# Expert weights in ten places instead of eight, with the first two pairs of experts fixed and loaded from the scan's end on

## The chip, the cores and the metric

One core of a Trainium2 chip runs the whole program. The metric is the device time of one execution in microseconds, the median of three runs.

## The reference, cut to what matters

The program is three transformer blocks over 512 tokens of width 1024. The first block ends in a mixture of 32 experts; each token goes to the best two of its group.

```python
x = x + gate1 * mixed                       # output projection of the mixers
hffn = _rmsnorm(x, norm_ffn_w) * (1.0 + scale2) + shift2
grp = argmax(softmax(hffn @ wg + bg))       # router: group, then two experts in it
top_logit, top_e = top_k((hffn @ we + be)[group], 2)
gate = pg_top * softmax(top_logit)
...
y[t] = sum over the two experts e of gate * ((silu(h @ w1[e]) * (h @ w3[e])) @ w2[e])
x = x + gate2 * y
```

Each expert has three matrices of 2 MB in float32: w1 (gate), w3 (up) and w2 (down); 96 in all, 201 MB.

## The kernel before, in words

Each engine has a list of functions that it runs in order (`block1_sync`, `block1_pe`, ...); semaphores tie them together. Around the change the order is: the recurrent scan of the gated delta heads (`scan_pe`), its output norm (`gdn_out_pe`), the output projection (`out_pe`), the norm n2, the router (`tokens_pe`, `tokens_act`, `tokens_act2`, `route_dve`), the expert stage (`moe_sync`, `moe_pool`, `moe_pe`, `moe_act`, `moe_dve`), then the second block.

The router ranks the experts by load and puts them in pairs, the heaviest with the lightest. A pair holds up to 128 rows of tokens. Pair 0 is always experts 0 and 1 (`r_bonus`, line 1821, pushes them to the ends of the ranking) with 64 rows each. The next four pairs, N_UNEVEN, split their rows 96 to 32, the rest 64 to 64. Tokens that do not fit give further pairs; `pairs_i` (line 1939) holds their number. `route_dve` writes `table_i` (line 1956), the experts of each pair. The signal `route_done` tells that the rows of each pair are known, `route_table` that the experts are.

For each pair POOL gathers 128 token rows from DRAM (`moe_pool`, line 2029). TensorE does, in the function `pair(i)` (line 2094):

```python
rows_turn(i)            # transposes of the gathered rows
down(i, last)           # transposes of the hidden row of pair i-1, then its down product
into(i, 0, this)        # gate product of pair i
comb(i, range(4))       # adds pair i-1 to its tokens, first half
into(i, 1, this)        # up product of pair i
comb(i, range(4, KD))
```

ScalarE and VectorE do the SiLU, the product of the two halves, the copies of the transposes and the sums into x.

The weights are loaded by SP in `moe_sync`. There are eight places of 16 KB a partition (`moe_w`, line 1958, and `moe_first`, 1967): the four parts of `ring`, which also holds the weights of all other layers; two in A[0:16]; and h with A[38:46], which serve only for pair 1's gates. After the output projection's last tile (line 1983) SP loads five matrices of pair 0, after `tok_out` (the token rows are in DRAM) the sixth, and after `route_done` and `route_table` pair 1's gates into the two extra places. From there each load waits until its place has been used: in the loop (line 2010) the order is up and down of pair i, then gate of pair i+1, and `loads` waits for `moe_upped`, `moe_downed` or `moe_gated` of the pair before.

All of a queue's transfers run on the same 16 DMA engines, and SP issues in program order: a wait in `moe_sync` holds back every load behind it. SP has no other work until the second block's weights (line 2252).

Of the kernel before, what the change touches and what calls it, by code (L numbers as in the profile page):

```python
# [14 lines left out]
ALU = mybir.AluOpType  # L15
# [23 lines left out]
N_UNEVEN = 4  # L39
N_SPILL = (2 * T - N_EXP) // CAP  # L40
# [16 lines left out]
           "rope_rot", "causal_add", "half_lo", "half_hi", "iota", "part")  # L57
# [187 lines left out]
def build(nc, w, out):  # L245
# [3 lines left out]
    with ctx:  # L249
# [47 lines left out]
        A = overlaid("A", [P, 48, T], [48 - PARTS_FROM], PARTS_FROM)  # L297
        square = sb("square", [P, len(SQUARES), P])
# [993 lines left out]
        def gdn_gates_pe(pe):  # L1292
# [7 lines left out]
            for i, half in enumerate(("half_lo", "half_hi")):  # L1300
                mm = pe.matmul(by_half[:, :, i, :], sq(half), g_, start=True, stop=True)
# [403 lines left out]
        route_w = A[:, 32, 0:288].rearrange("p (k n) -> p k n", k=KD)  # L1705
        grp8 = A[:, 33, 0:32]
        gmax8 = A[:, 33, 32:64]
        gidx8 = A[:, 33, 64:96].bitcast(U32)
        emax8 = A[:, 33, 96:128]
        eidx8 = A[:, 33, 128:160].bitcast(U32)  # L1710
        gsel = A[:, 33, 160:176]
        gneg = A[:, 33, 176:192]
        gexp = A[:, 33, 192:208]
        gtop = A[:, 33, 208:212]
        gid = A[:, 33, 212:216]
        eid = A[:, 33, 216:224]
        r1 = A[:, 33, 224:228]
        r2 = A[:, 33, 228:232]
        gates = A[:, 33, 232:240]
        rank = A[:, 33, 240:248]  # L1720
        over = A[:, 33, 248:256]
        slot_of = A[:, 33, 256:264]
        pos = A[:, 33, 264:272]
        up_to = A[:, 33, 272:280]
        tok_id = A[:, 33, 296:300]
        n_spill = A[:, 33, 304:336]
        spill_end = A[:, 33, 336:368]
        spill_start = A[:, 33, 368:400]
        by_rank = lambda i: A[:, 37, 32 * i:32 * i + 32]
        r_bonus, r_key, r_order, r_light, r_fold, r_extra, r_off, r_over, r_place = (by_rank(i) for i in range(9))  # L1730
        of_expert = A[:, 37, 288:384]
        step64 = A[:, 37, 384:392]
        step128 = A[:, 37, 392:417]
        up128 = A[:, 38, 0:P]
        of_token = A[:, 38, P:P + 24]
        wide = A[:, 22:24, :].rearrange("p a n -> p (a n)")
        reached = A[:, 38, 160:360]
        n_pairs = A[:, 33, 400:408]
        pairs_i = A[0:1, 33, 416:417].bitcast(I32)
        last_pair_i = A[0:1, 33, 417:418].bitcast(I32)  # L1740
        logits = A[:, 34, 0:144]
        el = A[:, 34, 144:272]
        ohs = A[:, 34, 272:400]
        ohs_before = A[:, 32, 288:448]
        table_f = A[:, 34, 400:448]
        table_i = A[0:1, 34, 448:496].bitcast(I32)
        oh = A[:, 35, 0:256]
        prod = A[:, 35, 256:512]
        slot_tok = A[:, 36, 0:N_PAIR].bitcast(U32)
        slot_cur = A[:, 36, 64:66].bitcast(U32)  # L1750
        slot_pairs = A[:, 36, 128:128 + 2 * N_PAIR]
        slot_now = A[:, 36, 192:194]
# [3 lines left out]
        logit_rows = A[0:36, 39, :]  # L1756
# [34 lines left out]
        def tokens_act(act):  # L1791
            act.wait_ge(*seen("y_gdn", GH))

            rw = A[:, 32, 0:288].rearrange("p (k n) -> p k n", k=KD)
            act.dma_start(rw[:, :, 0:4], w["router_group_w"].rearrange("(k p) n -> p k n", p=P))\
                .then_inc(sem("route_in"), 16)
            act.dma_start(rw[:, :, 4:36], w["router_expert_w"].rearrange("(k p) n -> p k n", p=P))\
                .then_inc(sem("route_in"), 16)

        def tokens_act2(act):  # L1800
            act.wait_ge(sem("logit_rows"), 1)
            act.activation(logit_rows, bank[5][0:36, :], ACT.Copy).then_inc(sem("logit_rows_here"), 1)
            for i in range(2 * TT):
                if i == 5:
# [3 lines left out]
                act.activation(W(i), bank[6 + i % 2][:], ACT.Copy).then_inc(sem("tok_rows_ready"), 1)  # L1808
            act.wait_ge(sem("tok_rows_ready"), 2 * TT)
            act.dma_start(tok_rows.rearrange("(t p) n -> p t n", p=P),  # L1810
                          A[:, 0:8, :].rearrange("p (t a) n -> p t (a n)", t=TT)).then_inc(sem("tok_out"), 16)
# [3 lines left out]
        def route_dve(dve):  # L1815
            step = ordered(dve, "route_dve")
            iota = square_iota
            dve.tensor_scalar(step64, iota[:, 0:8], float(CAP), None, ALU.mult)
# [3 lines left out]
            for i, far in enumerate((1.0, -1.0)):  # L1822
                dve.memset(r_bonus[:, i:i + 1], far * 2.0 ** 20)
            for t in range(TT):
                step(dve.tensor_scalar(tok_id[:, t:t + 1], part_id[:, 0:1], float(P * t), None, ALU.add))
# [67 lines left out]
            step(dve.tensor_scalar(r_extra, r_fold, 15.0 - N_UNEVEN, CAP / 2.0, ALU.is_gt, ALU.mult))  # L1893
            step(dve.scalar_tensor_tensor(r_extra, r_fold, 15.0, r_extra, ALU.is_lt, ALU.mult))
# [33 lines left out]
            for k in range(2):  # L1928
# [29 lines left out]
        moe_w = lambda s, i: (ring[:, i, :] if s == 0 and i < 3 else  # L1958
                              ring[:, 3, :] if i == 0 else
                              A[:, 8 * (i - 1):8 * i, :].rearrange("p a n -> p (a n)"))  # L1960
        rows_in = A[:, 16:18, :].rearrange("p a n -> p (a n)")
        rows_t = A[:, 20:22, :].rearrange("p a n -> p (a n)")
        moe_y_hi = A[:, 28:30, :].rearrange("p a n -> p (a n)")
# [2248 lines left out]
```

## Time and profile before

| | us |
|---|---|
| median of 3 runs | 3066.44 |
| lowest and highest | 3064.8, 3067.54 |
| span of the profiled execution | 3066.7 |
| expert stage in it: rows of pair 0 turned, down product of pair 15 started | 557.64, 1025.98 |

The profiled execution is given by its span, from the first to the last instruction; it stands 0.3 us above the median. The page shows the span in 40 slices of 76.7 us. In the rows, PE is TensorE, PEld its weight loads, DVE VectorE, ACT ScalarE, POOL GpSimd and SP the engine that issues the loads. An arrow in brackets names what ended the idle time ahead of an instruction. A float32 matmul counts as two instructions.

### The profile page before, as it was taken

Reading aid. Unit: us, or ns where it says so; the run is one execution under the profiler, and the core shown is the slowest. Engines: PE = TensorE matmul, PEld = TensorE weight load, DVE = VectorE, ACT = ScalarE, POOL = GpSimd, SP = SyncE. Lnnn points to the kernel's source line nnn. Section 1 sums busy time; section 2 is a strip of 40 time slices with the busy share of each in tenths; the row PEclk is TensorE's granted clock in tenths of the full one; section 3 lists DMA queues with packets and bytes.
Section 4 is the critical chain, followed back from the end, with each engine's and each line's share of the span. In section 5 each row is a group of like instructions: output and inputs, shape, how many; then the busy total and the mean of one; then the engine's idle time right before and its main releaser. Section 6 shows DMA issues by size and latency. Waiting matters only on the chain.

```text
span 3066.7 us, 37404 instructions
## 1 busy us (share of the span) xinstructions
PE 2841.5 (93%) x15284; PEld 2045.1 (67%) x15284; DVE 1673.3 (55%) x2730; ACT 1018.4 (33%) x1627; POOL 18.8 (1%) x36
## 2 busy tenths in 40 slices
PE   6997888998888899999999999999999978899998
PEld 4874755343434488786567788886877755678887
DVE  6665765332323543439445345556899968453444
ACT  3326233100000332544524322234222265543343
POOL 0000000000000000000000000000000000000000
PEclk9998998999999999999999999999999989999999
DMA  8431003899999722220221345520222210232220
GB/s 295 166 137 56 3 1 156 340 425 427 428 428 427 290 82 79 86 83 29 85 94 63 137 165 193 212 76 28 83 90 83 92 46 28 85 108 93 99 83 28
DMA packets 138179, 453.01 MB, mean 148 GB/s; under 512 B 7216, under 2 KB 10928, under 8 KB 125488
## 3 DMA queue, kind: packets, MB, share of 16 engines
q1 hardware_dynamic: 129968, 434.38, 37.1%
q10 hardware_dynamic: 5760, 8.14, 0.7%
q0 software_dynamic: 2304, 8.39, 0.7%
q8 instruction: 109, 1.79, 0.2%
q14 instruction: 38, 0.31, 0.0%
HBM read 446.70 MB, written 4.19 MB: 147 GB/s over the span
## 4 chain that ended last, share of the span: by engine, by line
PE 74%; DMA 10%; DVE 10%; ACT 3%; issue 2%; SPq 1%; DVEq 0%; ACTq 0%
PE bank L471 17%; PE bank L472 17%; PE bank L473 17%; DMA A<-in_expert_w 9%; PE bank L2065 4%; PE bank L2728 3%; PE bank L1441 1%; PE bank L599 1%; DVE ring_parts L467 1%; PE bank L2085 1%; DMA ring<-in_w_ada 1%; PE bank L3369 1%; PE bank L485 1%; DVE small L3712 0%; PE bank L492 0%
## 5 line engine op out<-in xcount | busy, mean ns | idle before, releaser
L473 PE MATMUL bank<-A_parts,ring_parts 128*128 128x512 f32 (+1 forms) x1008 | 393.8, 391 | 0.0
L467 DVE TENSOR_TENSOR ring_parts<-ring,A_parts 128x1024 fp32r<-128x1024 f32 x200 | 243.8, 1223 | 247.2 <-ACT A_parts L460 247.0
L460 ACT ACTIVATE A_parts<-ring 128x1024 fp32r<-128x1024 f32 x200 | 209.6, 1054 | 446.0 <-PE bank L473 414.8
L471 PE MATMUL bank<-A_parts 128*128 128x512 f32 x728 | 286.1, 393 | 3.4 <-DVE ring_parts L467 3.2
L472 PE MATMUL bank<-A_parts 128*128 128x512 f32 (+2 forms) x736 | 283.0, 385 | 0.0
L471 PE MATMUL bank<-h_parts,A_parts 128*128 128x512 f32 (+1 forms) x704 | 274.9, 390 | 2.3 <-DVE h_parts L2521 2.3
L472 PE MATMUL bank<-h_parts,A_parts 128*128 128x512 f32 x664 | 259.1, 390 | 0.0
L473 PE MATMUL bank<-h_parts,ring_parts 128*128 128x512 f32 x648 | 253.0, 390 | 0.0
L2065 PE MATMUL bank<-ring,A 128*64 128x512 f32 (+1 forms) x960 | 219.0, 594 | 36.4 <-DMA ring<-in_expert_w 23.7
L473 PEld LDWEIGHTS bank<-A_parts,ring_parts 128*128 128x128 f32 (+1 forms) x1008 | 189.4, 188 | 40.5
L472 PE MATMUL bank<-ring_parts 128*128 128x512 f32 x512 | 201.0, 393 | 0.0
L460 ACT ACTIVATE ring_parts<-ring 128x1024 fp32r<-128x1024 f32 x86 | 91.1, 1061 | 296.0 <-PE bank L473 292.2
L2065 PEld LDWEIGHTS bank<-ring,A 128*64 128x64 f32 (+1 forms) x960 | 72.4, 126 | 168.7 <-issue 167.4
L3472 DVE SCALAR_TENSOR_TENSOR A<-A,vecs 128x511 f32<-128x511 f32 (+14 forms) x240 | 176.5, 735 | 7.4
L473 PE MATMUL bank<-ring_parts 128*128 128x512 f32 x448 | 175.8, 392 | 0.0
L471 PE MATMUL bank<-h_parts,ring_parts 128*128 128x512 f32 x416 | 174.4, 419 | 0.0
L471 PEld LDWEIGHTS bank<-A_parts 128*128 128x128 f32 x728 | 136.7, 188 | 33.3 <-DVE ring_parts L467 4.0
L472 PEld LDWEIGHTS bank<-A_parts 128*128 128x128 f32 (+1 forms) x736 | 137.6, 187 | 28.2 <-issue 0.2
L467 DVE TENSOR_TENSOR ring_parts<-ring,ring_parts 128x1024 fp32r<-128x1024 f32 x86 | 105.1, 1224 | 92.5 <-ACT ring_parts L460 91.4
L471 PEld LDWEIGHTS bank<-h_parts,A_parts 128*128 128x128 f32 (+1 forms) x704 | 131.4, 187 | 31.2 <-issue 2.9
L2151 DVE SCALAR_TENSOR_TENSOR x<-bank,mod,x 128x512 f32<-128x512 f32 x128 | 87.7, 744 | 101.5 <-PE bank L2045 100.2
L472 PEld LDWEIGHTS bank<-h_parts,A_parts 128*128 128x128 f32 x664 | 125.1, 188 | 26.0 <-issue 0.5
(673 smaller groups left out, 5205.3 us busy)
## 6 DMA issues: line engine op xcount, KB each, us to landing
ring<-in_expert_w SPq DMA_DIRECT2D x62, 2048.0 KB, 17.4
ring<-in_w_in SPq DMA_DIRECT2D x37, 2048.0 KB, 8.3
A<-in_expert_w SPq DMA_DIRECT2D x33, 2048.0 KB, 21.3
ring<-in_w_ada SPq DMA_DIRECT2D x24, 2048.0 KB, 12.4
ring<-in_w_ff SPq DMA_DIRECT2D x16, 2048.0 KB, 8.2
ring<-in_w_ffn_gate SPq DMA_DIRECT2D x5, 2048.0 KB, 7.8
ring<-in_w_ffn_up SPq DMA_DIRECT2D x5, 2048.0 KB, 7.7
ring<-in_w_o SPq DMA_DIRECT2D x4, 2048.0 KB, 8.2
```

The costliest lines, as they stand in the source:

```text
L460: act.activation(parts(s.shaped(high(s.q % 2))), s.raw(), ACT.Copy).then_inc(sem("split_high"), 1)
L467: eng.tensor_tensor(parts(s.raw()), s.raw(), parts(s.shaped(high(s.q % 2))), ALU.subtract)\
L471: pe.matmul(out, parts(w_high), parts(r_low), start=start, stop=False)
L472: pe.matmul(out, parts(w_high), parts(r_high), start=False, stop=False)
L473: return pe.matmul(out, parts(w_low), parts(r_high), start=False, stop=stop)
L485: pe.matmul(out, parts(w_high[:, k, :]), parts(r_high(k)), start=(k == 0), stop=False)
L599: pe.matmul(bank[4][:], sq("mean"), squares(k % 2), start=(k == 0), stop=(k == KD - 1)).then_inc(sem("norm_summed"), 1)
L1441: mm = pe.matmul(dst[o, at64(j)], s(a)[o, at64(j)], moving, start=True, stop=True)
L2065: mm = pe.matmul(bank[4 + j][own_, :], rows_t[:, k * P + own_.start:k * P + own_.stop], weights(s, j)[:, k * T:(k + 1) * T], start=(k == 0 ...
L2151: dve.scalar_tensor_tensor(X(o), bank[COMB_BANK[o % 4]][:], mod[:, 40 + o:41 + o], X(o), ALU.mult, ALU.add).then_inc(sem("moe_added"), 1)
L2728: mm = pe.matmul(bank[tile % 4][:], ring_tile(g)[:, k, m * P:(m + 1) * P], rhs(k), start=(k == 0), stop=(k == KD - 1))
L3472: ins = dve.scalar_tensor_tensor(y[:, i:T], u[:, 0:T - i], tap, y[:, i:T], ALU.mult, ALU.add)
```

## The change

Ten places: A second set for gate and up is made of `spare`, a new buffer of 16 KB a partition, A[32:40], h and A[40:48]. Pairs with even numbers use the ring for gate and up, odd ones the second set. Down keeps one set, now in A[4:12] and A[24:32]. The router's scratch moves to other parts of A (the diff of these lines is a change of indices and is left out). Experts 2 and 3 become the fixed pair 1; four uneven pairs follow, and the number of pairs is rounded up to an even one, so that the loops run over two pairs at a time. On TensorE pairs 1 to 7 are written out, and the loop begins with pair 8. To make room, three of the nineteen constant squares go (their contents become three columns of another, used by broadcast), and the descriptor scratch shrinks.

```diff
+N_STATIC = 2
 SQUARES = (...
-           "rope_rot", "causal_add", "half_lo", "half_hi", "iota", "part")
+           "rope_rot", "causal_add", "iota")
+        spare = sb("spare", [P, KD * 512])
...
-                mm = pe.matmul(by_half[:, :, i, :], sq(half), g_, start=True, stop=True)
+                mm = pe.matmul(by_half[:, :, i, :], half_col(i).broadcast_to([P, P]), g_, start=True, stop=True)
...
         def route_dve(dve):
+            dve.wait_ge(*norm_at("n2", "scaled", KD))
...
-            for i, far in enumerate((1.0, -1.0)):
+            for i, far in enumerate((2.0, -2.0, 1.0, -1.0)):
                 dve.memset(r_bonus[:, i:i + 1], far * 2.0 ** 20)
...
-            step(dve.tensor_scalar(n_pairs, iota[:, 0:8], 2.0, None, ALU.mult))
+            step(dve.tensor_scalar(n_pairs, iota[:, 0:8], 4.0, None, ALU.mult))
...
-            step(dve.tensor_scalar(pairs_i, rank[0:1, 0:1], float(N_EXP // 2), None, ALU.add))
-            step(dve.tensor_scalar(last_pair_i, rank[0:1, 0:1], float(N_EXP // 2 - 1), None, ALU.add))
+            step(dve.tensor_scalar(pairs_i, rank[0:1, 0:1], 2.0, float(N_EXP // 2), ALU.mult, ALU.add))
+            step(dve.tensor_scalar(halves_i, rank[0:1, 0:1], float(N_EXP // 4), None, ALU.add))
+            step(dve.tensor_scalar(halves_less_i, rank[0:1, 0:1], float(N_EXP // 4 - 1), None, ALU.add))
...
+        GATE_W = ((ring[:, 0, :], ring[:, 1, :]), (spare[:, :], flat(A[:, 32:40, :])))
+        UP_W = ((ring[:, 2, :], ring[:, 3, :]), (flat(h[:, :, :]), flat(A[:, 40:48, :])))
+        DOWN_W = (flat(A[:, 4:12, :]), flat(A[:, 24:32, :]))
...
         def moe_sync(sp):
+            sp.wait_ge(*seen("scan_out", 2 * GN))
+            load_into(0, 1, 0, mats[0][2])
+            load_down(0, mats[2][0])
+            sp.wait_ge(*seen("y_gdn", GH))
+            load_down(1, mats[2][1])
+            load_into(0, 1, 1, mats[0][3])
             sp.wait_ge(sem("tile_ready"), L["out"][-1].first_tile + 4)
-            for s, j in ((0, 0), (1, 0), (0, 1), (0, 2), (1, 2)):
-                load(j, s, mats[j][s])
-            sp.wait_ge(sem("tok_out"), 16)
-            load(1, 1, mats[1][1])
-            sp.wait_ge(*seen("route_done", 1))
-            last = sp.value_load(last_pair_i, min_val=N_EXP // 2 - 1, max_val=N_PAIR - 1)
+            for j in range(2):
+                for s in range(2):
+                    load_into(j, 0, s, mats[j][s])
+            sp.wait_ge(*seen("tok_turned", 2 * TT))
+            load_into(1, 1, 0, mats[1][2])
+            less = halves(sp, less=True)
             sp.wait_ge(sem("route_table"), 1)
+            load_into(1, 1, 1, mats[1][3])
...
+            def intos(odd, es, after):
+                for j in range(2):
+                    sp.wait_ge(sem(f"moe_{('gated', 'upped')[j]}"), after)
+                    for s in range(2):
+                        load_into(j, odd, s, matrix(j, es[s]))
+            def downs(es, after):
+                sp.wait_ge(sem("moe_downed"), after)
+                for s in range(2):
+                    load_down(s, matrix(2, es[s]))
-            es = experts(1)
-            for s in range(2):
-                sp.dma_start(moe_first(s), matrix(0, es[s])).then_inc(sem(f"moe_first{s}"), 16)
-            loads(0, experts(2), 1)
-            loads(1, es, 1)
-            loads(2, es, 1)
-            with sp.Fori(2, last) as i:
-                es = experts(i)
-                loads(1, es, i)
-                loads(2, es, i)
-                loads(0, experts(i + 1), i + 1)
-            es = experts(last)
-            loads(1, es, last)
-            loads(2, es, last)
+            intos(0, experts(4), 1)
+            sp.wait_ge(sem("moe_downed"), 1)
+            for s in range(2):
+                load_down(s, mats[2][2 + s])
+            intos(1, experts(6), 2)
+            downs(experts(4), 2)
+            with sp.Fori(1, less) as k:
+                for odd in range(2):
+                    intos(odd, experts(4 * k + 4 + 2 * odd), 2 * k + 1 + odd)
+                    downs(experts(4 * k + 2 + 2 * odd), 2 * k + 1 + odd)
+            downs(experts(4 * less + 2), 2 * less + 1)
...
         def moe_pe(pe):
...
-            pair(1, EVEN, UNEVEN, weights=lambda s, j: moe_first(s), loaded=lambda s: (sem(f"moe_first{s}"), 16))
-            with pe.Fori(2, N_UNEVEN + 1) as i:
-                pair(i, UNEVEN, UNEVEN)
-            pair(N_UNEVEN + 1, UNEVEN, EVEN)
-            with pe.Fori(N_UNEVEN + 2, n) as i:
-                pair(i, EVEN, EVEN)
+            shares = [EVEN] * N_STATIC + [UNEVEN] * N_UNEVEN + [EVEN] * 2
+            for i in range(1, len(shares)):
+                pair(i, i % 2, i // 2, shares[i - 1], shares[i])
+            with pe.Fori(len(shares) // 2, halves(pe)) as k:
+                for odd in range(2):
+                    pair(2 * k + odd, odd, k, EVEN, EVEN)
             down(n, EVEN)
             comb(n, range(KD))
...
         def moe_dve(dve):
+            dve.wait_ge(sem("tok_out"), 16)
...
-    nc = bacc.Bacc("TRN2", target_bir_lowering=False, num_devices=1)
+    nc = bacc.Bacc("TRN2", target_bir_lowering=False, num_devices=1, dynamic_dma_scratch_size=2048)
```

Here `load_into(j, odd, s, src)` loads into GATE_W (j = 0) or UP_W (j = 1) and `load_down(s, src)` into DOWN_W; each place has its own semaphore. `halves(eng)` reads half the number of pairs into a register of that engine.

## Rows read from the trace of the kernel before

**Rows 1.** The page's 40 slices: busy tenths of the DMA engines, and GB/s.

```profile
DMA  8431003899999722220221345520222210232220
GB/s 295 166 137 56 3 1 156 340 425 427 428 428 427 290 82 79 86 83 29 85 94 63 137 165 193 212 76 28 83 90 83 92 46 28 85 108 93 99 83 28
```

**Rows 2.** Chain that ended last, expert stage: start us, us, what.

```profile
592.79 7.07 PE bank L2065 x64
...
620.22 7.00 PE bank L2065 x64
...
862.53 7.10 PE bank L2065 x32
870.33 22.72 DMA A<-in_expert_w
893.18 7.10 PE bank L2065 x32
...
1014.52 7.10 PE bank L2065 x32
...
1025.98 7.10 PE bank L2085 x32
```

**Rows 3.** TensorE's timeline, a step in mid-stage and the end: start us, us, what.

```profile
874.04 0.61 PE L2085 MATMUL bank<-ring,A 128*64 128x512 f32 x1 [0.97 <-DVE A L2132]
...
883.08 7.09 PE L2065 MATMUL bank<-ring,A 128*64 128x512 f32 x32 [1.95 <-DMA ring<-in_expert_w]
...
1035.87 0.79 PE L2044 MATMUL bank<-A_parts 128*128 128x512 f32 x1 [2.80 <-DVE A_parts L2144]
...
1042.49 7.03 PE L2201 MATMUL bank<-x,A 128*128 128x512 f32 x16
```

**Rows 4.** DMA issues from 380 to 1070 us: count, KB each, median us to landing.

```profile
ring<-in_expert_w SPq DMA_DIRECT2D x62, 2048.0 KB, 17.4
A<-in_expert_w SPq DMA_DIRECT2D x33, 2048.0 KB, 21.3
...
tok_rows<-A ACTq DMA_DIRECT2D x1, 2048.0 KB, 11.2
...
A<-tok_rows,A POOLq DMA_INDIRECT x16, 10.9
```

**Rows 5.** SP's timeline: first load after the table, first load after gate 0.

```profile
556.77 0.35 SPq L2006 DMA_DIRECT2D h<-in_expert_w  x1
...
567.14 7.05 SPq L1981 DMA_DIRECT2D ring<-in_expert_w  x3
```

**Rows 6.** Landing times: load issued at 557.31, load issued at 1004.17, all of L1981.

```profile
DMA to landing us min/median/max: 14.0/14.0/14.0
...
DMA to landing us min/median/max: 20.0/20.0/20.0
...
DMA to landing us min/median/max: 7.4/18.4/26.4
```

**Rows 7.** Start of the kernel: one window (last columns clock, DMA, GB/s), and one issue.

```profile
25.00:30.00 5.00, 5.00 (x9) 1.84 (x8) 4.79 (x7) 2.19 (x5) 0.00 (x0) 1.00 1.05 387
...
square<-in_squares ACTq DMA_DIRECT2D x1, 1216.0 KB, 6.6
```

**Rows 8.** Router and first gather, timelines of TensorE, POOL and VectorE.

```profile
512.49 8.95 PE L1763 MATMUL bank<-h,A 128*36 128x512 f32 x16 [3.17 <-ACT h L687]
...
557.64 1.05 PE L2053 MATMUL bank<-square,A 128*128 128x128 f32 x8
...
552.20 1.19 POOL L2029 DMA_INDIRECT A<-tok_rows,A  x1 [0.87 <-POOL A L2025]
...
522.67 0.17 DVE L1830 TENSOR_TENSOR A<-bank,rows 128x16 f32<-128x16 f32 x1 [5.30 <-PE bank L1769]
...
549.48 0.21 DVE L1942 COPY A<-bank 128x48 f32<-128x48 f32 x1 [0.81 <-PE bank L1788]
```

**Rows 9.** Window at the end of the expert stage; last columns: granted clock, DMA, GB/s.

```profile
1036.00:1038.00 2.00, 2.00 (x5) 1.61 (x6) 0.75 (x1) 0.03 (x1) 0.00 (x0) 0.50 0.97 279
```

More of the change, by code:

```diff
@@ L1299, in gdn_gates_pe @@
                 pe.matmul(by_block(32)[:, :, 4 * d:4 * d + 4], sq(STR[1 - d]), g4, start=True, stop=True)
-            for i, half in enumerate(("half_lo", "half_hi")):
-                mm = pe.matmul(by_half[:, :, i, :], sq(half), g_, start=True, stop=True)
+            for i in range(2):
+                mm = pe.matmul(by_half[:, :, i, :], half_col(i).broadcast_to([P, P]), g_, start=True, stop=True)
             mm.then_inc(signal("gate_sums"), 1)
@@ new lines, in build @@
+        gidx8 = A[:, 44, 64:96].bitcast(U32)
+        emax8 = A[:, 44, 96:128]
+        eidx8 = A[:, 44, 128:160].bitcast(U32)
+        gsel = A[:, 44, 160:176]
+        gneg = A[:, 44, 176:192]
+        gexp = A[:, 44, 192:208]
+        gtop = A[:, 44, 208:212]
+        gid = A[:, 44, 212:216]
+        eid = A[:, 44, 216:224]
+        r1 = A[:, 44, 224:228]
+        r2 = A[:, 44, 228:232]
+        gates = A[:, 44, 232:240]
+        rank = A[:, 44, 240:248]
+        over = A[:, 44, 248:256]
+        slot_of = A[:, 44, 256:264]
@@ new lines, in build @@
+        up128 = A[:, 46, 0:P]
+        of_token = A[:, 46, P:P + 24]
+        wide = A[:, 0:2, :].rearrange("p a n -> p (a n)")
+        reached = A[:, 46, 160:360]
+        n_pairs = A[:, 44, 400:408]
+        pairs_i = A[0:1, 22, 416:417].bitcast(I32)
+        halves_i = A[0:1, 22, 417:418].bitcast(I32)
+        halves_less_i = A[0:1, 22, 418:419].bitcast(I32)
+        logits = A[:, 47, 0:144]
+        el = A[:, 47, 144:272]
+        ohs = A[:, 47, 272:400]
+        ohs_before = A[:, 20, 288:448]
@@ L2054, in rows_turn, with into @@
                 mm.then_inc(sem("moe_rows_turned"), 1)
-            def into(i, j, shares, weights=moe_w, loaded=None):
+            def into(i, j, odd, nth, shares):
                 if j == 0:
@@ L2061, in into @@
                 for s in range(2):
[L2062 removed]
+                    pe.wait_ge(sem(f"moe_w{j}{s}{odd}"), 16 * nth + 16)
                 for k in range(KD):
@@ L2065, in into @@
                         mm = pe.matmul(bank[4 + j][own_, :], rows_t[:, k * P + own_.start:k * P + own_.stop],
-                                       weights(s, j)[:, k * T:(k + 1) * T], start=(k == 0), stop=(k == KD - 1))
+                                       into_w(j, odd)[s][:, k * T:(k + 1) * T], start=(k == 0), stop=(k == KD - 1))
                 mm.then_inc(sem(("moe_gated", "moe_upped")[j]), 1)
@@ L2080, in down @@
                     pe.wait_ge(sem(f"moe_w2{s}"), 16 * i)
-                wt = [moe_w(s, 2).rearrange("p (f n) -> p f n", f=4) for s in range(2)]
+                wt = [DOWN_W[s].rearrange("p (f n) -> p f n", f=4) for s in range(2)]
                 for h_ in range(2):
@@ L2090, in moe_pe, with pair @@
             rows_turn(0)
-            into(0, 0, EVEN, loaded=lambda s: (sem(f"moe_w0{s}"), 16))
-            into(0, 1, EVEN)
-            def pair(i, last, this, **first):
+            for j in range(2):
+                into(0, j, 0, 0, EVEN)
+            def pair(i, odd, nth, last, this):
                 rows_turn(i)
                 down(i, last)
-                into(i, 0, this, **first)
+                into(i, 0, odd, nth, this)
                 comb(i, range(4))
-                into(i, 1, this)
+                into(i, 1, odd, nth, this)
                 comb(i, range(4, KD))
-            pair(1, EVEN, UNEVEN, weights=lambda s, j: moe_first(s), loaded=lambda s: (sem(f"moe_first{s}"), 16))
-            with pe.Fori(2, N_UNEVEN + 1) as i:
-                pair(i, UNEVEN, UNEVEN)
-            pair(N_UNEVEN + 1, UNEVEN, EVEN)
-            with pe.Fori(N_UNEVEN + 2, n) as i:
-                pair(i, EVEN, EVEN)
+            shares = [EVEN] * N_STATIC + [UNEVEN] * N_UNEVEN + [EVEN] * 2
[4 more added lines that the diff above has]
+                    pair(2 * k + odd, odd, k, EVEN, EVEN)
             down(n, EVEN)
```

127 lines of the change are left out of this document (51 added, 76 removed).

## Prediction

> Notation: G, U and D with a number are the two gate, two up and two down matrices of that expert pair. "Down 15" is TensorE's 32 matmuls with D15, which close the last pair.
>
> **What bounds the kernel now.** I read the slices first [rows 1]. The DMA digit is 9 from slice 9 to 13, at 425 to 428 GB/s, and slices 5 and 6 (307 to 460 us) move 3 and 1 GB/s: a full queue stands behind an empty one.
>
> Next, the chain of waits [rows 2]. In the second half of the expert stage it alternates between a wait for in_expert_w and the 32 matmuls of an up product, every 893.18 - 862.53 = 30.65 us, which is 5.107 us for each of a pair's six matrices (with one gather of rows). Between 592.79 and 620.22 the chain has only TensorE in it: the same step without a wait for weights takes 27.4 us. So each pair has 3.2 us of slack on TensorE, and DMA sets the end. The end is the last such step: up 15 starts at 1014.52 when its matrix has landed, down 15 at 1025.98, 11.5 us later.
>
> The timeline of TensorE shows where the slack is spent today [rows 3]: 1.95 us before the gate product and the rest before the up product, apart from 0.97 us before the down product, which is the copy of the hidden row and not DMA.
>
> The list of transfers has 62 + 33 matrices [rows 4], and one more goes to h [rows 5]: 96, so 16 pairs.
>
> **What the change does, and its sum.** Before, six matrices are asked for ahead of the table (lines 1984 to 1987), and the other 90 go from 556.77 us on [rows 5]. After, nine are loaded by the end of the router and the tenth (second half of U1) starts when the table is known, at about 556. The four new early loads fall into the empty stretch and the out projection behind it. But the next load, G2, has to wait until gate 0 has been used; today's loads of that pair's gates are released by the same event, at 567.14 [rows 5]. A single matrix lands in 7.4 us at best [rows 6], the tenth so near 564: the queue is empty for some 3 us and restarts at 567.14. There are 86 matrices to go, in the order in which SP issues them: G2 U2 D1 G3 U3 D2 ... G15 U15 D14 D15. Before, it was U and D of a pair and G of the next.
>
> This order decides. D14 comes behind U15, so TensorE has G15 and U15 lying ready and waits for D14; then it still owes down 14, gate 15, combine, up 15, combine, hidden row, down 15: a whole step of 27.4 us, where today 11.5 us follow the last wait. Step by step:
> - Restart. The two matrices that start on an idle queue at 556.77 are in 557.31 + 14.0 - 556.77 = 14.5 us after the first issue [rows 5, 6]; the quickest single landing and one more at the even pace would be 7.4 + 5.1 = 12.5 us. I take 14.5, because there too the gather of the next rows has just been issued. G2 is in at 581.6.
> - Through D14 there are 14 x 6 - 2 = 82 more, at 5.107 us: 418.8 us. The whole stage before, from 557.31 + 14.0 = 571.3 to the last landing at 1004.17 + 20.0 [rows 6], took 452.9 us for 88, 5.147 each, or 422.1 for 82. I take the even pace, because a deeper queue removes hesitations. D14 lands at 1000.5 (ends 998.4 and 1003.7).
> - TensorE from there: 0.1 to see the landing (893.18 against 870.33 + 22.72 in the chain, [rows 2]) and 27.4 us. Down 15 starts at 1028.0 instead of 1025.98: **+2.0 us** (-0.1 to +5.2).
> - D15 is released when down 14 ends, 7.1 us after D14, at 1007.7; with 14.5 us it lands at 1022.2, 5.8 us before it is needed. So this wait costs nothing; a transfer of over 20 us would.
> - The queue never runs dry in between. D of the next pair is released 7.1 us after D lands, with four matrices (20.4 us) still in the queue; G and U are released earlier still. D1 lands at 581.6 + 20.4 = 602.0; down 1 comes 11.5 us after up 1, which starts at 592.79 today, so it isn't wanted before 604.3. D2 lands at 632.7 and is wanted at 631.7: TensorE's first wait.
> - Start of the kernel. The chain begins with a wait for w_ada behind a full queue at 387 GB/s, in which the squares lie [rows 7]; three of nineteen go, 192 KB of 1216: **-0.5 us** (0 to -0.5).
>
> The Trainium skill, page "DMA: Bandwidth & Descriptors", section "Anatomy of one DMA — SWDGE (gpsimd) path", puts a transfer at about 2.0 us plus its bytes at 436 GB/s (fitted for GpSimd's queue). By that the two matrices of the restart would land in 11.6 us, and the sum would be 2.9 us lower; the rows' 14.5 us decide.
>
> At nothing, with their cover: the router's weights now share the queue with two matrices, but are issued at the out projection's start and first used at 512.49 [rows 8], over 40 us later; if they came later than that, all behind would move by the delay. The token rows' write (11.2 us [rows 4]) again shares the queue with five matrices in all, and POOL's first gather wants it only at 552.20 [rows 8]. Two memsets and the wait for n2 stand ahead of 5.30 us in which VectorE waits for logits, the third integer conversion ahead of 0.81 us in which it waits for the slots [rows 8]; its new wait for the token rows lies behind the table. SP has nothing behind its new waits but expert loads. TensorE's second register load, which no row isolates, falls in a pair with 3.2 us of slack. The out projection, which now has traffic beside it, needn't slow down: 32 matmuls take 7.10 us at 893.18 under a full queue and at 1025.98 beside an empty one [rows 2]. Two broadcast operands in a gate sum are two small matmuls.
>
> Sum: 2.0 - 0.5 = **+1.5 us**. The profiled span is 3066.7 us, 0.3 above the median of the three runs, 3066.44; so 3067.9, **3068**. The bounds of the terms give 3065.8 to 3071.6. A measurement of this kernel can tell about 0.2%, 6.1 us, from no change.
>
> **Rivals.**
>
> *The clock falls before the last downs.* Today the slack lies in pieces; after, it is one wait before down, 0.97 + 3.2 = 4.2 us. At the end of the stage TensorE stands idle for 2.80 us, and the granted clock then reads 0.50, the 1.2 GHz level [rows 3, 9]; after 1.95 us of idling the gate product still takes 7.09 us, as at full clock [rows 3]. The combine matmuls behind the fall take 1042.49 - 1035.87 = 6.6 us [rows 3], so up to half, 3.3 us, is lost. In mid-stage that is about what the next pair's slack pays back, so falls would come in every second pair, and only one at D14 shows: 3068 + 3.3 = 3071.2, with the bounds 3069.1 to 3074.9. Whether 14 is such a pair hangs on whether the idling before D2 (0.97 + 1.0 = 2.0 us) already drops it; the rows leave open what lies between 1.95 and 2.80. The Trainium skill, page "TensorE: Matmul & The Clock Gate", section "HAM oscillation — how this bites in real kernels", says that a loop which waits for a transfer at every tile can lose the clock at every tile; by that rule D14 loses it too, and this trace agrees only for 2.80 us.
>
> *The end follows the last landing.* If TensorE were not behind at the end, down 15 would start with D15's landing: 567.14 + 14.5 + 84 x 5.107 = 1010.6, 15.4 us earlier; 3051 with the start. For it: four early loads more, and a chain that is now DMA. Against: D14 stands behind U15 in SP's order, and 27.4 us of TensorE follow it. It needs D14 about 17 us earlier than the pace allows, or an overlap that I overlook.
>
> *The gathers get slow (slower).* The descriptor scratch shrinks to 2048 bytes, which no row here shows. Place: gather 0, which lies on the path from 552.20 to 557.64 [rows 8] and shifts gate 0, G2 and all behind it one for one. It decides from 4.7 us later on, where the total passes 3072.6; at twice its time, 3068 + 5.4 = 3073.4. In mid-stage a gather (10.9 us median [rows 4]) has a step of 27.4 us to hide in, so it costs there only beyond twice its time. Against: POOL spends 1.19 us on issuing one [rows 8], and one is in flight at a time.
>
> *It doesn't do what it says.* A second pair fixed as experts 2 and 3, and pairs counted in twos, could add pairs: two cost 61 us, 3129. By the reference's routing of these inputs experts 0 to 3 get 38, 49, 48 and 54 tokens (64 fit), the four heaviest others 88, 82, 78 and 67 (96 fit), their partners 8 at most (32 fit): 16 pairs still.
>
> **How the numbers follow.** Forecast 0.47 (within 0.2%), clock 0.33 (of which 0.09 over the bound), last landing 0.11 (faster), gathers 0.08 and more pairs 0.01 (slower). Faster 0.11, same 0.47 + 0.24 = 0.71, slower 0.09 + 0.08 + 0.01 = 0.18. The range takes in the forecast and the clock with their bounds, and below them the spread of the three runs (1.6 us under the median): 3064 to 3075; the last landing and slow gathers at their worst are left out.
>
> **What would show it.** Right: four loads between the scan's end and the out projection's; an empty queue from about 564 to 567; from pair 3 on, TensorE waiting for weights only before down, about 3 us; D14 within 2 us of 1000.5 and down 15 at 1028, with D15 already there. For the clock: 0.5 in windows behind those waits. Wrong: waits before gate or up, a pair step of other than 30.65 us, 18 rounds, or rows of pair 0 there only after 560.

## The result, and the profile after

The kernel after the change takes 3079.62 us (median of 5 runs, 3078.16 to 3080.26), beside 3066.44 us (3064.8 to 3070.76, also 5 runs) for the kernel before in the same comparison: 1.0038 times as long, 95% interval 1.0028 to 1.0049. A second, later comparison gave 3078.15 beside 3069.14 us, 1.0026 (1.0016 to 1.0035). So the change costs 9 to 13 us where the forecast had +1.5, and the result lies above the range.

The profiled execution after has a span of 3076.1 us and took 3078.16 us. First the chain that ended last, expert stage (start us, us, what); it answers to [rows 2].

```profile
550.63 8.37 PE bank L592 x12
559.00 0.90 PE bank L2079 x8
...
561.05 13.95 PE bank L2091 x64
...
633.96 8.80 PE bank L2111 x64
...
643.45 21.02 DMA A<-in_expert_w
...
982.11 21.02 DMA A<-in_expert_w
...
1003.26 8.78 PE bank L2111 x32
1012.05 6.87 PE bank L2091 x32
...
1020.96 7.04 PE bank L2091 x32
...
1032.36 7.10 PE bank L2111 x32
```

L2111 is the down product, L2091 gate and up. The wait for weights now stands ahead of down. When D14 is there, at 1003.26, a whole step of TensorE still follows: down 14, gate 15, up 15, down 15. Before, the last wait was ahead of up 15 and 11.5 us followed it. The second thing to see is the length of the down products behind a wait: of the thirteen that waited for weights, eleven took 8.78 to 8.80 us, one (at 725.85) 9.51 and one (at 695.20) 7.11; the last one, which did not wait for weights, took 7.10.

TensorE's waits from 560 to 1040 us say the same (line, releaser: us in total, times, longest):

```profile
PE bank L2111 <- DMA A<-in_expert_w: 35.6, 13, 4.3
PE bank L2111 <- DVE A L2159: 3.4, 3, 1.9
PE bank L2091 <- ACT A L2200: 1.2, 1, 1.2
```

No gate or up product (L2091) waits for weights any more. Next the windows around D14's landing and at the end of the stage. Behind the window stand its length, the busy time of TensorE, its weight loads, VectorE, ScalarE and GpSimd with the number of instructions, and in the last three columns granted clock, share of the DMA engines and GB/s. The last row is the combine behind down 15 and answers to [rows 9].

```profile
998.00:999.00 1.00, 1.00 (x6) 0.79 (x6) 1.00 (x3) 0.00 (x0) 0.00 (x0) 1.00 0.85 360
999.00:1000.00 1.00, 1.00 (x10) 0.96 (x9) 1.00 (x2) 0.00 (x0) 0.00 (x0) 1.00 0.58 246
1000.00:1001.00 1.00, 0.74 (x7) 0.55 (x5) 0.99 (x3) 0.70 (x2) 0.00 (x0) 1.00 0.39 164
1001.00:1002.00 1.00, 0.00 (x0) 0.00 (x0) 0.96 (x3) 0.38 (x1) 0.00 (x0) 1.00 0.19 82
1002.00:1003.00 1.00, 0.00 (x0) 0.00 (x0) 0.07 (x1) 0.00 (x0) 0.00 (x0) 1.00 0.04 16
...
1003.00:1007.00 4.00, 3.73 (x10) 1.34 (x12) 0.00 (x0) 0.00 (x0) 0.00 (x0) 0.60 0.00 0
...
1042.00:1044.00 2.00, 1.76 (x8) 1.46 (x9) 0.95 (x3) 0.14 (x1) 0.00 (x0) 1.00 1.01 247
```

D14's engines don't finish together: their share falls from 0.85 to 0.04 over five microseconds, and the wait lasts until the slowest is through. TensorE stands still in the meantime, and the granted clock then falls to 0.60 on the mean of the next four microseconds. Ahead of the combine at the end TensorE idles 2.80 us in both kernels (from 1039.44 to 1042.24 in this one); before had a clock of 0.50 behind it, here it is 1.00.

SP's timeline has the loads where the diff puts them (start us, us, engine, line); it answers to [rows 5].

```profile
446.27 0.34 SPq L1994 DMA_DIRECT2D spare<-in_expert_w  x1
...
506.76 2.04 SPq L1994 DMA_DIRECT2D ring<-in_expert_w  x4
...
555.19 0.33 SPq L1994 DMA_DIRECT2D A<-in_expert_w  x1
568.34 0.87 SPq L1994 DMA_DIRECT2D ring<-in_expert_w  x2
```

### The profile page after: what moved, and what is told of

It reads as the page before. It is cut to its first block, busy times and chain, and to the rows that moved or that the text cites. A ratio compares the mean times of both kernels' runs of the same rounds, so it can differ in the third digit from the quotient of the medians.

```text
span 3076.1 us, 37324 instructions
## 1 busy us (share of the span) xinstructions
PE 2862.1 (93%) x15284; PEld 2044.9 (66%) x15284; DVE 1673.4 (54%) x2733; ACT 1018.5 (33%) x1627; POOL 18.8 (1%) x36
## 4 chain that ended last, share of the span: by engine, by line
PE 71%; DVE 12%; DMA 10%; ACT 3%; issue 2%; SPq 1%; DVEq 0%; ACTq 0%
PE bank L473 16%; PE bank L475 16%; PE bank L474 16%; DMA A<-in_expert_w 9%; PE bank L2111 4%; PE bank L2756 3%; DVE A L3500 2%; DVE ring_parts L469 2%; PE bank L2091 1%; PE bank L1443 1%; PE bank L601 1%; DMA ring<-in_w_ada 1%; PE bank L3397 1%; PE bank L487 1%; DVE small L3740 1%
## 5 line engine op out<-in xcount | busy, mean ns | idle before, releaser
L2111 PE MATMUL bank<-A 128*64 128x512 f32 (+1 forms) x640 | 134.4, 686 | 39.0 <-DMA A<-in_expert_w 35.6
L475 PEld LDWEIGHTS bank<-h_parts,ring_parts 128*128 128x128 f32 x648 | 122.1, 188 | 25.8
```

Of the source, the lines that this page charges most:

```text
L475: return pe.matmul(out, parts(w_low), parts(r_high), start=False, stop=stop)
L2111: mm = pe.matmul(bank[h_][own_, :], hid_t[:, f * P + own_.start:f * P + own_.stop], wt[s][:, f, h_ * T:(h_ + 1) * T], start=(f == 0), stop ...
```

## The experiments

All are edits of the kernel after, except where "before" is named. The stage is the time from the start of gate 0 to that of down 15 in the run's own chain of waits; "behind" is the rest, the span less the start of down 15. The ratio is to the kernel before, run beside it. Stage and "behind" are of one execution each, the median is of 5 to 12. Apart from the first one, the comparisons ran on four chips, on which the kernel before has medians of 3068.33 to 3069.22 us. Its second profile comes with a median of 3067.03 from 11 runs, 2.1 under its 3069.14 beside them, so a difference of 2 us between two medians says little.

| kernel | median us | ratio (95%) | stage | behind |
|---|---|---|---|---|
| before, first profile | 3066.44 | | 466.1 | 2040.7 |
| before, second profile | 3067.03 | 0.9996 (0.9987 to 1.0005) | 467.3 | 2037.3 |
| after, first profile | 3079.62 | 1.0038 (1.0028 to 1.0049) | 471.3 | 2043.7 |
| after, second profile | 3078.15 | 1.0026 (1.0016 to 1.0035) | 471.6 | 2041.5 |
| gate, down, up in SP's loop | 3068.97 | 1.0001 (0.9992 to 1.0010) | 463.4 | 2044.7 |
| order of need | 3062.42 | 0.9977 (0.9968 to 0.9986) | 459.1 | 2041.7 |
| filler in the waits | 3071.38 | 1.0009 (1.0000 to 1.0018) | 470.2 | 2040.1 |
| gate, down, up and filler | 3062.84 | 0.9982 (0.9974 to 0.9991) | 460.5 | 2040.7 |
| rows of gather 0 first | 3076.78 | 1.0024 (1.0015 to 1.0034) | 472.6 | 2045.6 |
| filler in pairs 3 to 7 | 3072.77 | 1.0017 (1.0008 to 1.0026) | 469.8 | 2038.0 |
| filler in pairs 8 to 15 | 3076.80 | 1.0026 (1.0017 to 1.0035) | 469.6 | 2045.2 |
| before, with filler | 3073.51 | 1.0018 (1.0009 to 1.0027) | 468.6 | 2042.7 |
| 4 matmuls ahead of gate 0 | 3078.55 | 1.0029 (1.0019 to 1.0039) | 472.6 | 2045.4 |
| 8 matmuls ahead of gate 0 | 3081.87 | 1.0038 (1.0025 to 1.0050) | 472.4 | 2045.7 |

**Is it the order of the tail?** SP hands out the down matrices between gate and up.

```diff
+            def one(j, odd, es, after):
...
                 for odd in range(2):
-                    intos(odd, experts(4 * k + 4 + 2 * odd), 2 * k + 1 + odd)
+                    es = experts(4 * k + 4 + 2 * odd)
+                    one(0, odd, es, 2 * k + 1 + odd)
                     downs(experts(4 * k + 2 + 2 * odd), 2 * k + 1 + odd)
+                    one(1, odd, es, 2 * k + 1 + odd)
```

> SyncE hands out gate, down, up instead of gate, up, down in the loop: the down matrices of pair i+1 go into the queue between the gate and the up matrices of pair i+2. Theory (the tail order is the loss: every matrix of pair 15 is in the queue ahead of the down matrices of pair 14, so 24.5 us of TensorE work is left when those land): they land two matrices (10.2 us) earlier, down 14 is released at about 993 instead of 1003.3, down 15 starts at about 1022 instead of 1032.4, and the time is about 10 us under the kernel after the change, about 3070. Rival (the queue's pace in the loop is the loss, not its order): the waits stay where they are and the time stays within 2 us of 3079.6.

Its chain at the end of the stage:

```profile
972.87 21.14 DMA A<-in_expert_w
994.14 8.71 PE bank L2118 x32
1002.86 6.87 PE bank L2098 x32
1011.76 7.02 PE bank L2098 x32
1023.15 7.10 PE bank L2118 x32
```

Down 14 starts at 994.14 instead of 1003.26, down 15 at 1023.15 instead of 1032.36, 9.2 us earlier, and the median is that of the kernel before. The order is a cause; the rival, the pace in the loop, falls as the main one. The clock still falls: 8.71 us for down 14.

**The order of need.** Pairs 4 to 7 in that order, and from pair 8 on gate, up, down of one pair.

```diff
+            for i in range(4, 8):
+                es = experts(2 * i)
+                one(0, i % 2, es, i - 1)
+                downs(experts(2 * i - 2), i - 1)
+                one(1, i % 2, es, i - 1)
+            downs(experts(14), 7)
+            with sp.Fori(4, less) as k:
                 for odd in range(2):
-                    intos(odd, experts(4 * k + 4 + 2 * odd), 2 * k + 1 + odd)
-                    downs(experts(4 * k + 2 + 2 * odd), 2 * k + 1 + odd)
-            downs(experts(4 * less + 2), 2 * less + 1)
+                    es = experts(4 * k + 2 * odd)
+                    intos(odd, es, 2 * k - 1 + odd)
+                    downs(es, 2 * k + odd)
```

> The first three pairs are loaded as in the kernel after the change; pairs 4 to 7 in the order gate, down, up, and from pair 8 on each pair's six matrices in the order gate, up, down of the same pair. Theory (the order is the loss, the bytes are not): the last matrices to land are the down matrices of pair 15, at about 1013.5, and with the second of them still to land the last down starts at about 1009 to 1015 instead of 1032.4; the time is 17 to 20 us under the kernel after the change, about 3060, and under the kernel before it. Rival (the queue runs dry where the down matrices wait for their places, since only two are there): the pairs' period grows from 30.64 us to over 32, and the time is over 3075.

TensorE's waits from 600 to 1040 us in it (L2102 is gate and up, L2122 down), and one window with the granted clock third from the end:

```profile
PE bank L2122 <- DVE A L2170: 12.1, 12, 1.9
PE bank L2102 <- DMA A<-in_expert_w: 9.2, 7, 2.0
PE bank L2122 <- DMA A<-in_expert_w: 9.0, 3, 4.0
PE bank L2102 <- DMA ring<-in_expert_w: 8.9, 6, 2.0
```

```profile
780.00:1000.00 220.00, 195.66 (x912) 89.28 (x910) 62.63 (x100) 21.90 (x37) 7.13 (x13) 1.00 1.01 427
```

The queue doesn't run dry (427 GB/s). From pair 8 on the slack lies in pieces of at most 2.0 us ahead of gate and up, and the clock stays at 1.00; two downs ahead of that, behind waits of 3.2 and 4.0 us, took 10.03 us each. Down 15 starts at 1018.87, some 4 us later than the latest expected, because the last wait is ahead of up 15 again. That matrix lands at 1007.28, 7.1 us earlier than in before (992.94 + 21.45 = 1014.39), and 11.6 us follow in both: this is what the four early loads are worth when the order lets them count. The time is 15.7 us under the 3078.15 of after. This version beats both kernels.

**Does the wait cost the clock?** Three more of the matmuls with which the program already fills waits (six instructions, 2.6 us), on a free bank, ahead of each down product from pair 3 on.

```diff
-            def rows_turn(i):
+            def rows_turn(i, busy=0):
...
+                keep_busy(pe, busy, 2)
...
-                rows_turn(i)
+                rows_turn(i, 0 if isinstance(i, int) and i < 3 else 3)
```

> TensorE does 2.6 us of matmuls on a free bank in each pair from the fourth on, in the slack that the wait ahead of down leaves. Theory (the clock falls because TensorE stands still there, and each down then takes 8.8 us instead of 7.1): the granted clock stays at 1.0 through the pairs, down 14 takes 7.1 us, down 15 starts 1.7 us earlier, the waits ahead of the downs end where they did, and the time falls by about 1.7 us. Rival A (the 1.7 us are given back in the clock elsewhere): down 14 takes 7.1 us and the time stays. Rival B (the fall comes from the loads themselves or from heat): the clock falls to 0.5 all the same.

The end of its chain, and then the same window in this kernel and in after:

```profile
978.97 22.71 DMA A<-in_expert_w
1001.81 7.09 PE bank L2112 x32
...
1029.21 7.10 PE bank L2112 x32
```

```profile
600.00:1000.00 400.00, 378.75 (x2089) 167.43 (x2087) 115.76 (x185) 38.58 (x66) 14.97 (x26) 1.00 1.00 425
```

```profile
600.00:1000.00 400.00, 366.14 (x2016) 158.33 (x2013) 116.41 (x186) 38.36 (x65) 14.97 (x26) 0.95 1.01 427
```

The loads flow as before; the clock is 1.00 instead of 0.95, and down 14 takes 7.09 us. So the fall hangs on TensorE's standing still, and rival B, the loads, is out. The stage shows 1.1 to 1.4 us of it, near the 1.7 expected, but the median fell by 6.8 us (5 to 9 us by the ratios), which neither the theory nor a rival had. Both edits at once should tell whether the two losses are separate:

> Both edits at once: gate, down, up in SyncE's loop, and 2.6 us of filler on TensorE in every pair from the fourth on. Theory (the two losses are separate: the order of the tail and the lower clock at the waits): the granted clock stays at 1.0, down 14 starts where it did with the order alone (994 us, give or take the start of the stage) and takes 7.1 instead of 8.7 us, down 15 starts 1.6 us earlier than 1023.15, and the time is 1 to 3 us under the 3069.0 of the order alone. Rival (TensorE becomes the bound, as 27.4 + 2.6 us leave 0.6 of slack): the period of a pair grows over 30.7 us and the time is over 3070.

They are: down 14 starts at 992.78 and takes 7.09 us, down 15 starts at 1020.17, and the pairs keep up, with 29.97 us from one to the next on TensorE. The median is 3062.84 us, 6.1 below the order alone, where the stage explains 2.9. The filler's median gain is again larger than what the stage shows.

**Where is the rest?** Both unaltered kernels were profiled again.

> The kernel after the change, unaltered, timed again beside the kernel before, with a second profile. Its second profile is to tell what of the 13 us is the kernel's own and what is chance. Theory: the stretch from the first gate of the pairs to down 15 is again some 5 us longer than before (471.3 against 466.1 us in the first profiles), down 14 takes 8.8 us at the lower clock, and the time is again 10 to 15 us over that of before on this chip. Rival (the 13 us were partly the chip or the hour): the difference comes out at 6 us or less. The filler ahead of gate 0, which took 8.4 us in the first profile and 6.8 in four others, should be back at 6.8 if that was chance, and gate 0 then starts near 559.7.

> The kernel before, unaltered, for a second profile. Theory (the kernels differ in the expert stage alone): from down 15 to the end it takes 2040.7 us within about 3 us, as in the first profile, and the profiles after the change (2039.8 to 2045.6 so far) overlap with that; what differs is where the granted clock falls in the later blocks. Rival (the change slows the later blocks as well): the second profile of before shows its clock falls at the same places as the first and stays under 2041, with all those after the change on average 2 us or more above it. Ratio to the kernel before 1.000 within its interval.

The stage repeats within 1.2 us and differs by 4.0 to 5.5. The medians differ by 9.0, a little under the 10 to 15 expected. The filler ahead of gate 0 took 8.37 us again, so that is not chance of one run, though seven edits with the same filler lines had 6.8 to 6.9. It is the clock: in after it stands at 0.50 until 556 us, in the kernel with gate, down, up it is back at 1.00 at 554; why it rises later is open.

Behind the stage both profiles of before (2037.3, 2040.7) lie below both of after (2041.5, 2043.7), by 3.0 (first profiles) and 4.2 us (second); but two profiles of one kernel themselves differ by 3.4 and 2.3, and four edits of after have 2038.0 to 2041.7. The rival's figure came in: the eleven profiles of after and its edits have 2042.9 on the mean, the two of before 2039.0. The medians point the same way, as 9.0 less 4.0 to 5.5 for the stage leaves 3.5 to 5.0.

The second profile of before also shows that this kernel can lose the clock: an up product behind a wait took 8.80 us there, the next one 7.10.

```profile
762.84 8.80 PE bank L2065 x32
...
793.01 7.10 PE bank L2065 x32
```

If falls in the stage led to falls behind it, the pairs in which the filler stands should matter. `rows_turn(i, 3 if isinstance(i, int) and i > 2 else 0)` puts it in pairs 3 to 7, `rows_turn(i, 0 if isinstance(i, int) else 3)` in 8 to 15.

> The filler of the earlier run (2.6 us of matmuls on TensorE in a pair's slack) in pairs 3 to 7 alone, so that the clock may fall in pairs 8 to 15. The filler in all of them took 6.8 us off the median, of which the stage from gate 0 to down 15 shows only 1.3; the rest lies behind the stage, where profiles with clock falls in the stage had 81 to 92 us at the lower clock behind it, and those with few or none 70 to 81. Theory A (only the fall at down 14 and its state matter, in the stage and behind it): no gain, 3077 to 3080, with down 14 at 8.8 us and over 81 us at the lower clock behind the stage. Theory B (each fall of the stage costs something later): about half of the gain, 3073 to 3076. Rival (what lies behind the stage has nothing to do with the falls in it): the same as the kernel after the change, but the time at the lower clock behind the stage may be anything from 70 to 92 us.

> The same filler in pairs 8 to 15 alone; the clock may fall in pairs 2 to 7. Theory A: all of the gain, about 3071, with down 14 at 7.1 us and 70 to 81 us at the lower clock behind the stage. Theory B: about half of the gain, 3073 to 3076. Rival (no link): 1.3 to 1.7 us under the kernel after the change, about 3076.5, and the time at the lower clock behind the stage anything from 70 to 92 us.

> The same filler in the kernel before, from pair 2 on, as a control. Theory (the filler helps because it keeps the clock up through the waits, and before has few falls: none in its first profile, four in its second, at up products): 0 to 2 us less than before, 3067 to 3069. Rival (the filler helps any of these kernels, whatever the clock does in the stage): 5 us or more less than before, 3064 or below. It can also cost: before's slack lies ahead of gate and up, and 2.6 us of work ahead of down may move them.

The theories fail. The filler in the head alone gives 3072.77, near theory B's half; in the tail alone it gives 3076.80, what the rival (no link) had. With the filler in the head alone falls remain, from pair 7 on at every second down (down 13 took 9.79 us, down 14 just 7.09), and the part behind is the shortest but one; with it in the tail alone none is left from pair 8 on, and that part is among the longest; and before with filler, without a fall, got 5.2 us slower (3073.51 beside 3068.33), of which the stage shows 1.3 to 2.5. Nor does the time at the lower clock behind the stage sort by falls in it: summed from the clock's records it is 89 us in the first profile of before, without a fall, and 89 in that of after. Over all profiles it goes from 66 us (2038.0, filler in pairs 3 to 7) to 97 us (2045.4 to 2045.7).

Of the same 30 us behind the stage (1110 us after down 15; third last column the clock) in before, in after and in the kernel with the filler in the head:

```profile
2136.00:2166.00 30.00, 28.77 (x122) 24.30 (x121) 17.29 (x27) 12.50 (x16) 0.00 (x0) 0.83 0.20 71
```

```profile
2142.00:2172.00 30.00, 28.97 (x114) 24.35 (x115) 16.98 (x26) 11.54 (x16) 0.00 (x0) 0.77 0.15 52
```

```profile
2141.00:2171.00 30.00, 28.05 (x124) 23.32 (x123) 17.51 (x28) 12.49 (x16) 0.00 (x0) 0.89 0.20 71
```

The same part of the program runs at a mean clock of 0.83, 0.77 and 0.89. Laid side by side from down 15 on, the traces part almost only in stretches in which one of them is at the lower clock. The exception is 1.3 of the 3.0 us between the first profiles: at 1986.88 us TensorE waits 1.14 us for VectorE in after, at full clock, and not in before.

**Gather 0 or the filler?** One kernel holds back the second half of U1 until the rows of gather 0 are in, two change the six filler matmuls that TensorE does ahead of them.

```diff
+            sp.wait_ge(sem("moe_rows"), 16)
             load_into(1, 1, 1, mats[1][3])
```

> SyncE waits for the landed rows of gather 0 before it issues the second half of the first up set. Theory (that load shares the engines with gather 0 and makes it 1.2 us longer): the first gate of the pairs starts at about 559.9 instead of 561.05, the wait ahead of down 2 ends about 1.2 us earlier if the queue does not run dry meanwhile, and the time falls by about 1.2 us. Rival A (the queue is what counts, and the load that is issued some 3 us later costs as much as the gather gains): no change within 1 us. Rival B (gather 0 is slow because of the smaller descriptor scratch): gate 0 stays at 561.

```diff
-            keep_busy(pe, 6, 0)
+            keep_busy(pe, 4, 0)
```

> Four instead of six filler matmuls ahead of the rows of pair 0 on TensorE, otherwise the kernel after the change. Two questions. First, whether this filler or gather 0 sets the first gate: if the filler, gate 0 starts up to 1.7 us earlier (near 558.3 to 559.3); if the gather, it stays at 560. Second, what decides the stretch behind the stage, which took 2037 to 2046 us from down 15 to the end in profiles whose work there is the same. Theory (the clock's falls there hang on where the work stands in time): a shift of the whole stage by a microsecond or so changes the part behind it by more than the shift, and the median leaves 3078 by over 3 us in one direction or the other. Rival (they hang on chance alone, run by run): the median follows the shift, 3077 to 3079, and the single runs spread as before.

> Eight instead of six of the same filler matmuls: gate 0 starts 1.7 us later, and with it the loads that its end releases, so down 15 moves by 1.7 us as well. Theory (where the work stands in time decides the falls behind the stage): the median moves by something else than 1.7 us, by over 3 us from 3080. Rival (chance alone): 3079 to 3081.

The landing of gather 0, from its issue (551.87 us in after; us, minimum, median, maximum), is nearly what it was before, 4.6 us:

```profile
DMA to landing us min/median/max: 4.8/4.8/4.8
```

The rows are in at 556.7 us, and TensorE turns them at 559.00, when its filler ends. With the load held back the gather takes 4.7 us, and gate 0 starts at 561.27, since the gather was issued 1.8 us later in that run (553.7): the theory of a collision falls, though the median, 1.4 us under the second one of after, is near what it forecast, and so does rival B, whose number came true for another reason. With four filler matmuls gate 0 starts at 559.18, with eight at 562.21: the filler sets it. Behind the stage these three have 2045.4 to 2045.7 us although they start it 3 us apart, so the time at which the work stands there doesn't decide the falls either; for four matmuls the median is in the rival's range, for eight it is 3081.87, 0.9 above that range and short of the theory's 3083.

## Why the prediction was wrong

**The order was right.** The wait stands ahead of down alone, and a whole step follows D14; moving D14 two matrices forward gave 9.2 of 10.2 us back.

**Start of the loads: 1.2 us late.** The prediction put gather 0 on the path from 552.20 to 557.64 [rows 8]. It was in at 556.8 there; TensorE's filler set the end, and at 8.37 instead of 6.87 us it moved gate 0 by 1.2 us and with it G2, 568.34 instead of 567.14. In the second profiles gate 0 of after comes 0.5 us earlier than that of before (560.33 against 560.79), so these 1.2 us belong to the first pair of executions.

**Restart: 2.0 us shorter than taken.** G2's second load landed 12.1 us after its issue:

```profile
DMA to landing us min/median/max: 12.1/12.1/12.1
```

That is 580.9, 12.5 us after the first issue, the lower of the two values weighed, not 14.5. The Trainium skill ("DMA: Bandwidth & Descriptors", "Anatomy of one DMA — SWDGE (gpsimd) path") puts it, as an estimate, at 11.6; its figure is for GpSimd's queue, and the 12.5 measured here decide.

**Pace: the term that failed in the sum.** "I take the even pace, because a deeper queue removes hesitations": 5.107 us a matrix. From 580.9 to D14's landing at 982.11 + 21.02 = 1003.13 it was 422.2 us for 82, 5.149 each; the pace over the whole stage of before, 5.147, which the prediction set aside, is that number. 3.4 us. The even pace itself holds from D7's landing, 788.61, to D14's, the drain included: 214.52 us for 42, 5.108 each. The loss lies ahead of that. The ten matrices from 580.9 to D2 (612.45 + 21.37 = 633.82) took 52.9 us, 1.8 more than at the even pace, and D6 and D7 landed 31.64 and 31.26 us after the one before instead of 30.64. The landings of D5, D6 and D7, start us, us, what:

```profile
702.99 22.72 DMA A<-in_expert_w
...
736.03 21.32 DMA A<-in_expert_w
...
766.97 21.64 DMA A<-in_expert_w
```

In those two pairs the queue moved 426 and 427 GB/s, as much as elsewhere. A reason that fits, but that no run isolates: a load is there when its slowest engine is done, and the engines had parted. At 998.00 D14 had 868 KB to go by the windows shown above, 2.0 us at 427 GB/s, so by the moving of bytes alone it was in near 1000.0, some 3 us before it landed. What sets the engines apart in some pairs and not in others is open.

**Clock: the rival came, in another size.** It was given 0.33. In after it fell at 12 of the 13 waits in the first profile and at all 13 in the second, not at every second one, and took 8.78 - 7.10 = 1.7 us from down 14 instead of 3.3 from the combine. In mid-stage that is hidden, as the queue sets the pace; at D14 it is on the path. The alternation that the rival described did come, in four edits of after, over the last pairs, with downs of 9.5 to 9.9 us, so a loss of 2.4 to 2.8. In the kernel with the rows of gather 0 first:

```profile
942.45 9.75 PE bank L2112 x32
...
973.11 7.10 PE bank L2112 x32
...
1003.72 9.83 PE bank L2112 x32
```

The condition that the rival gave, the length of the idling, with 1.95 us too short and 2.80 enough, doesn't hold. In after waits of 2.50 us lost the clock (down at 911.32) and one of 2.52 kept it (at 695.20), and in the first profile of before an up product behind 3.52 us still ran at full clock:

```profile
699.11 7.09 PE L2065 MATMUL bank<-ring,A 128*64 128x512 f32 x32 [3.52 <-DMA ring<-in_expert_w]
```

The Trainium skill's rule ("TensorE: Matmul & The Clock Gate", "HAM oscillation — how this bites in real kernels") that a loop can lose the clock at each wait is what the trace of after shows, at 12 of its 13 waits; with the waits cut into pieces of 2.0 us it doesn't.

Together, 1.2 - 2.0 + 3.4 + 1.7 = 4.3 us, and down 15 starts 4.4 us later than the 1028.0 forecast. That is the stage's part of the miss. The bounds that the prediction gave to pace and clock would have held it, as 3068 + 4.4 = 3072.4; what follows took the time out of its range.

**Behind the stage nothing was to change; it did.** The prediction had no term for it, and it was 3.0 us in the first profiles, 4.2 in the second. The gain of 0.5 at the start is there where it arises, as the wait for w_ada ends at 34.82 and 35.15 us instead of 35.74 and 35.93. It is lost by gate 0, which starts between 559.05 and 561.05 us in kernels that are the same up to there. So the span misses its forecast, 3068.2, by 4.4 + 0.5 + 3.0 = 7.9 us.

**The profiled execution was not at the median.** The prediction set the span, 3066.7, beside the median of the times and read 0.3. In every run the time is about 2 us over the span (3078.16 against 3076.1). The time of that execution is not on record; by this, an estimate, it was 3068.7, 2.3 us above the median, and the one after stands 1.5 below its own. That is the rest: 7.9 + 2.3 + 1.5 = 11.7 of the 11.6 us by which the median missed 3068.0. It is chance of single executions: 102 of the kernel before, over the four later comparisons, lie between 3062.51 and 3074.37, and the second comparison of the same two kernels gave +9.0, close to the +9.4 of the two spans.

What stays open: why the part behind the stage takes longer in some kernels. Most of it goes with the places and the length of the clock's falls there, and what sets these isn't known. Neither the falls in the stage, nor new code (three edits of after have 2038 to 2041 us), nor a shift by some microseconds sorts the profiles. It is 3 to 5 us of the 9.

The other rivals: the end did not follow the last landing (D15, asked for at 1012.2 with some 12 us to land, was in 7 us before down 15); gathers land as before; 96 matrices are loaded still.

## What to carry over

With a deep queue the order in which matrices are asked for decides what is left to do when the last one that is waited for lands; ask for them in the order of need. Look at where the slack lies: in pieces of up to 2.0 us it kept the clock here, in one wait of 2.5 us or more it lost it at most pairs, though not at all, and 2.6 us of matmuls that compute nothing got it back. Take a pace from landing to landing over the whole stretch, restart included, and not from its even middle alone. And set a forecast beside several executions: one profile of the kernel before can stand 2 us off its median.

## What the runs showed of the hardware

The 16 DMA engines don't finish together: at a drain their share goes from 0.85 to 0.04 in five microseconds. The length of a wait did not decide whether TensorE lost its clock: 2.50 us lost it, 2.52 and 3.52 kept it. The same instructions, behind the stage, took 2037.3 to 2045.7 us, for the most part by where and how long the granted clock stood at its lower level, 66 to 97 us in all. And filler matmuls can cost: the kernel before got 5 us slower by them.
